# Thirteen modulation chunks moved from TensorE to VectorE behind the input projections

**Profiler page.** The page is one execution under the profiler, slowest core; times in us unless marked ns, Lnnn a source line. Parts: engine busy times, 40 slices in busy tenths (PEclk is TensorE's granted clock), DMA queues, the critical chain, the costliest instruction groups (busy, mean ns, idle before and its releaser), DMA issues.

```text
span 1577.8 us, 26136 instructions
## 1 busy us (share of the span) xinstructions
PE 1533.6 (97%) x9918; PEld 1035.2 (66%) x9918; DVE 823.4 (52%) x1796; ACT 417.2 (26%) x922; POOL 190.7 (12%) x356
## 2 busy tenths in 40 slices
PE   6999999999999999999999999999999999999996
PEld 4655446766665577788888655556666667788883
DVE  2323524467676676454545721524567766644446
ACT  1322113355554410100000412113455541000001
POOL 0111110000000000212121110210000000122212
PEclk9999999999999999999999999999999999999998
DMA  9642111731001487689898771113711035688884
GB/s 360 200 146 107 54 50 65 227 135 41 15 28 41 140 320 275 221 316 343 328 335 295 285 258 54 54 53 117 243 63 41 15 108 189 229 301 309 318 321 186
DMA packets 103210, 283.50 MB, mean 180 GB/s; under 512 B 18728, under 2 KB 32552, under 8 KB 93352
## 3 DMA queue, kind: packets, MB, share of 16 engines
q1 hardware_dynamic: 91728, 261.03, 46.5%
q0 software_dynamic: 10800, 20.99, 3.5%
q10 hardware_dynamic: 584, 0.14, 0.0%
HBM read 262.52 MB, written 38.53 MB: 191 GB/s over the span
## 4 chain that ended last, share of the span: by engine, by line
PE 90%; DVE 4%; DMA 2%; issue 2%; ACT 1%; POOL 1%; SPq 0%; DVEq 0%; POOLq 0%; ACTq 0%
PE S L1300 18%; PE S L1693 16%; PE B L1466 8%; PE S L1386 8%; PE S L1704 8%; PE PT L1407 5%; PE B L1443 5%; PE B L1321 3%; PE B L1204 3%; PE PT L1618 2%; DMA arena<-in_w_mod 2%; PE S L1321 2%; PE S L1557 1%; PE S L1577 1%; PE PT L1577 1%
## 5 line engine op out<-in xcount | busy, mean ns | idle before, releaser
L1300 PE MATMUL S<-arena 128*128 128x512 f32 (+3 forms) x768 | 296.0, 535 | 2.4 <-ACT arena L962 2.4
L1693 PEld LDWEIGHTS S<-arena 128*128 128x128 f32 x2304 | 263.0, 192 | 17.2 <-issue 17.2
L1693 PE MATMUL S<-arena 128*128 128x128 f32 x2304 | 263.5, 275 | 0.0
L1300 PEld LDWEIGHTS S<-arena 128*128 128x128 f32 x768 | 139.9, 190 | 122.6 <-issue 102.3
L1069 ACT ACTIVATE arena<-S,nmax 128x768 f32<-128x768 f32 (+1 forms) x200 | 154.8, 778 | 144.9 <-DVE nmax L2190 120.7
L2190 DVE TENSOR_REDUCE nmax<-S 128x1 f32<-128x768 f32 (+1 forms) x168 | 133.2, 826 | 70.6 <-PE S L1386 60.5
L1466 PE MATMUL B<-arena 128*128 128x512 f32 x320 | 153.7, 602 | 0.6 <-DVE arena L2248 0.5
L1386 PE MATMUL S<-arena 64*128 64x256 f32 (+5 forms) x624 | 135.2, 472 | 2.2 <-ACT arena L1069 2.2
L1407 PEld LDWEIGHTS PT<-cst,arena 128*128 128x128 f32 x768 | 86.9, 141 | 65.3 <-issue 51.9
L1704 PE MATMUL S<-arena 128*128 128x512 f32 x288 | 129.5, 592 | 0.0
L1407 PE MATMUL PT<-cst,arena 128*128 128x128 f32 x768 | 114.5, 278 | 5.2 <-issue 4.0
(11 more groups left out here) (325 smaller groups left out, 1752.6 us busy)
## 6 DMA issues: line engine op xcount, KB each, us to landing
arena<-in_w_mod SPq DMA_DIRECT2D x24, 2048.0 KB, 10.7
arena<-in_moe_w_gate SPq DMA_DIRECT2D x36, 1024.0 KB, 7.3
arena<-in_moe_w_up SPq DMA_DIRECT2D x36, 1024.0 KB, 9.0
arena<-in_moe_w_down SPq DMA_DIRECT2D x36, 1024.0 KB, 5.2
arena<-in_w_in SPq DMA_DIRECT2D x6, 2048.0 KB, 8.0
arena<-y SPq DMA_DIRECT2D x20, 512.0 KB, 5.9
arena<-mod SPq DMA_DIRECT2D x16, 512.0 KB, 7.0
arena<-in_tokens SPq DMA_DIRECT2D x12, 512.0 KB, 9.8
```

Source lines behind the costliest of these rows:

```text
L1300: mm = pe.matmul(ubank[u % 4][:, c0:PANEL_W[p]], hT[:, k, t * P:(t + 1) * P], panel[p][:, k, c0:], start=k == 0, stop=k == KT - 1)
L1693: mm = pe.matmul(to, wgu[b][:, w, k * DE + h * P:k * DE + (h + 1) * P], XT[b][:, k, :], start=k == 0, stop=k == KT - 1)
```

**Timings so far.**

| | before |
|---|---|
| median of 3 runs | 1576.59 us (1574.71 to 1581.21) |
| the profiled execution | 1579.66 us, its span 1577.8 us |
| TensorE (PE) busy | 1533.6 us, 97% |
| VectorE (DVE) busy | 823.4 us, 52% |
| ScalarE (ACT) busy | 417.2 us, 26% |
| GpSimd (POOL) busy | 190.7 us, 12% |
| chain that ended last | PE 90%, DVE 4%, DMA 2%, issue 2% |

**Computes.**

```python
for l in range(DEPTH):
    mod = jax.nn.silu(c) @ w_mod[l] + b_mod[l]          # (1, 1024) @ (1024, 6144)
    mod_c = jax.nn.silu(c_ctx) @ w_mod[l] + b_mod[l]
    sh1, sc1, g1, sh2, sc2, g2 = jnp.split(mod[:, None, :], 6, axis=-1)
    sh1c, sc1c, g1c, sh2c, sc2c, g2c = jnp.split(mod_c, 6, axis=-1)
    h = modulate(rms_norm(x, norm_mix[l]), sh1, sc1)     # needs chunks 0 to 3
    hc = modulate(rms_norm(xc, norm_mix[l]), sh1c, sc1c)
    u, uc = h @ w_in[l], hc @ w_in[l]                    # split among four attention mixers
    ...
    x = x + g1 * (mixers @ w_out[l])
    h2 = modulate(rms_norm(x, norm_ffn[l]), sh2, sc2)
    x = x + g2 * moe_ffn(h2, ...)                        # 16 experts, top 2, one shared
    # the context stream does the same in layer 0 alone (g1c, sh2c, sc2c, g2c)
```

**Patch.** Chunks 4 to 9 of layer 0 and 4 to 10 of layer 1 are summed over the 8 rows of k on VectorE, for both conditioning vectors in layer 0 and for one in layer 1: a multiply and seven multiply-adds of 128 partitions x 512 elements for each vector. A few of these follow VectorE's own work of each unit. What is left, the sum over 128 partitions, is done on TensorE by a matmul per quarter and vector with a column of ones as stationary operand (`pick`). Chunk 10 of layer 0 and 11 of layer 1 are multiplied as before at the opening of attention, and chunk 11 of layer 0 inside it. Loads wait for VectorE's sums (`mod_acc`); in layer 0 chunks 4 to 10 all go into `slot[2]`, in layer 1 they alternate between buffers.

```diff
-MODS_AT = {3: 4, 6: 5, 9: 6}
+MODS_AT = {5: 4, 8: 5, 11: 6, 14: 7, 17: 8, 20: 9}
-FAR_STEPS = {4: 8, 6: 9, 7: 10, 9: 11}
-MODS_LATE = {u + 2: n for u, n in MODS_AT.items()}
+V_MODS = (range(4, 10), range(4, 11))
+V_MOD_AT = [{u: [] for u in range(NTU)} for _ in range(DEPTH)]
+for _i in range(2 * KT * len(V_MODS[0])):
+    V_MOD_AT[0][1 + 3 * (_i // 16) + _i % 16 * 3 // 16].append((V_MODS[0][_i // 16], _i % 16 // 2, _i % 2))
+for _i in range(KT * len(V_MODS[1])):
+    V_MOD_AT[1][_i // 3 if _i < 48 else 18 + (_i - 48) // 3].append((V_MODS[1][_i // KT], _i % KT, 0))
+MODS_LATE = {4: 4, 7: 5, 9: 6, 12: 7, 15: 8, 17: 9, 22: 10}
+AT_OPENING = (NMCH - 2, NMCH - 1)
+FAR_AT = ({9: 11}, {})
...
-        mod_w = [[slot[0], slot[2], mod_w2, mod_w3] + [slot[2]] * 6 + [mod_w2, slot[2]],
-                 mod_late + [slot[1], mod_w5, slot[2], mod_w5] + [slot[2]] * 2 + [mod_w2, slot[2], mod_w2]]
+        mod_w = [[slot[0], slot[2], mod_w2, mod_w3] + [slot[2]] * 7 + [mod_w2],
+                 mod_late + [slot[1], mod_w5, slot[2], mod_w5, slot[2], mod_w5] + [slot[2]] * 3]
...
-                def mod_load(l, n, free):
+                def mod_load(l, n, free, taken=0):
+                    if taken:
+
+                        sp.wait_ge(s["mod_acc"], taken)
...
-                    for n in range(5, 7):
-                        mod_load(0, n, n)
+                    mod_load(0, 5, 0, 1)
                     win_load(0, 2, T)
+                    mod_load(0, 6, 0, 2)
...
-                    mod_load(0, 7, 7)
+                    mod_load(0, 7, 0, 3)
                     win_load(0, 3, 2 * T)
+                    mod_load(0, 8, 0, 4)
+                    mod_load(0, 9, 0, 5)
...
                     win_load(0, 4, 3 * T)
+                    mod_load(0, 10, 0, 6)
...
                     mod_load(1, 5, 0)
+                    mod_load(1, 6, 0, 7)
                     win_load(1, 2, T)
-                    for n in range(6, 8):
-                        mod_load(1, n, n - 1)
+                    mod_load(1, 7, 0, 8)
+                    mod_load(1, 8, 0, 9)
+                    mod_load(1, 9, 0, 10)
                     win_load(1, 3, 2 * T)
+                    mod_load(1, 10, 0, 12)
                     win_load(1, 4, 3 * T)
+                    mod_load(1, 11, 0, 13)
...
+                def mod_sum(l, n, bank):
+
+                    pe.wait_ge(s["mod_acc"], len(V_MODS[0]) * l + n - 3)
+                    for r in range(2 - l):
+                        for q in range(4):
+                            mm = pe.matmul(bank[32 * q:32 * q + 32, 0:MODQ], pick[:, 1 - r:33 - r], mod_acc[n][:, r, q * MODQ:(q + 1) * MODQ],
+                                           start=r == 0, stop=r == 1 - l)
                     mm.then_inc(s["mod_mm"], 1)
...
                         if mod is not None and not half:
                             pe.wait_ge(s["mod_row"], NMCH * l + mod)
-                            mod_product(l, mod, B6)
+                            mod_sum(l, mod, B6)
...
-                pe.wait_ge(s["mod_row"], NMCH * l + FAR)
-                mod_product(l, FAR, B6)
+                pe.wait_ge(s["mod_row"], NMCH * l + AT_OPENING[l])
+                mod_product(l, AT_OPENING[l], B6)
...
-                    if n in FAR_STEPS:
-
-                        pe.wait_ge(s["u_evac"], min(UNIT0[l] + NTU + 6, UNIT0[l + 1]) if n < 5 else UNIT0[l + 1])
-                        pe.wait_ge(s["mod_row"], NMCH * l + FAR_STEPS[n])
-                        mod_product(l, FAR_STEPS[n], B7)
+                    if n in FAR_AT[l]:
+
+                        pe.wait_ge(s["u_evac"], UNIT0[l + 1])
+                        pe.wait_ge(s["mod_row"], NMCH * l + FAR_AT[l][n])
+                        mod_product(l, FAR_AT[l][n], B7)
...
+                def mod_part(n, k, r):
+
+                    acc, w = mod_acc[n][:, r, :], mod_w[l][n][:, k, :]
+                    if k == 0:
+                        which, count = mod_in(l, n)
+                        dve.wait_ge(s[f"mod_w_in{which}"], count)
+                        if n == 10:
+                            dve.wait_ge(s["hT_tr"], 2 * T)
+                        elif n >= 6:
+                            dve.wait_ge(s["mod_mm"], NMCH * l + n - 1)
+                        ins = dve.tensor_scalar(acc, w, cs[:, k, r:r + 1], None, ALU.mult)
+                    else:
+                        ins = dve.scalar_tensor_tensor(acc, w, cs[:, k, r:r + 1], acc, ALU.mult, ALU.add)
+                    if k == KT - 1 and r == 1 - l:
+                        ins.then_inc(s["mod_acc"], 1)
+                    else:
+                        prep_ch.done(ins).sync()
...
                     if 0 <= u - 19 < T:
                         diff_apply(u - 19)
+                    for n, k, r in V_MOD_AT[l].get(u, []):
+                        mod_part(n, k, r)
```

More of the change, by code:

```diff
@@ L227, in program @@
         cs = sb("cs", [P, KT, 32])
+        pick = sb("pick", [P, 33])
         modcol = sb("modcol", [P, 2, 2, KT])
@@ L249, in program @@
         last_sq, last_rs = rsum[:, 0:TL], rinv[:, 0:TL]
-        ARENA = 49928
+        ARENA = 49900
         arena = sb("arena", [P, ARENA])
@@ L318, in program @@
         assert take.at[0] <= QKV_END + 6 * 352 + 3 * 384 + 2 * 768 + 2 * 384
+        take = region(WIN_END + (SL_DK + 1) * NTOK)
+        acc_0, acc_1 = take(2, MCH), take(2, MCH)
+        assert take.at[0] <= WIN_END + (SL_DQ + 2) * NTOK
+        acc_last = arena[:, XT_START + 2 * D - 832:XT_START + 2 * D - 832 + MCH].unsqueeze(1)
+        mod_acc = {n: (acc_0, acc_1)[n % 2] for n in range(4, 10)}
+        mod_acc[10] = acc_last
         take = region(0)
@@ L471, in program @@
                  "xa_in", "scored", "neg_max", "exp_done", "rinv_ready", "comb_done", "p_tr", "pt_v", "pt_s", "pv_done", "o_v", "o_s",
-                 "v_o", "d_stat", "d_rs", "rinv_wide", "d_fin", "op_mm", "res_mul", "x1_ready", "x1_sq",
+                 "v_o", "d_stat", "d_rs", "rinv_wide", "d_fin", "op_mm", "res_mul", "x1_ready", "mod_acc",
                  "h2_scaled", "h2_ready", "x1_stored", "h2_stored", "s_g2_in",
@@ L696, in _ @@
                     small_load(0)
-                    sp.wait_ge(zeros_set, 3)
+                    sp.wait_ge(zeros_set, 4)
                     sp.dma_start(rel_d.rearrange("o (a c) -> (o a) c", a=P), relpad).then_inc(rel_step, 16)
-                    for n in range(5, 7):
-                        mod_load(0, n, n)
+                    mod_load(0, 5, 0, 1)
                     win_load(0, 2, T)
+                    mod_load(0, 6, 0, 2)
                     sp.wait_ge(rel_step, 16)
@@ L744, in _ @@
                         sp.dma_start(qk[96:P, to, SEQ:NTOK], qk[rows, SL_DK + i // 2, SEQ:NTOK]).then_inc(copies_in, 16)
-                mod_load(l, 8, 8)
+                sp.wait_ge(s["u_mm"], UNIT0[l + 1])
                 if l == 0:
[L747 to L753, removed]
+                    mod_load(0, 11, 0)
                 for kv in range(2):
@@ L757, in _ @@
                 sp.dma_start(wout[:, 2:4, :], A["w_out"][l][2 * P:4 * P, :].rearrange("(k p) n -> p k n", p=P)).then_inc(s["wout_in"], 16)
-                mod_load(l, 11, 10)
-                sp.wait_ge(s["mod_mm"], NMCH * (l + 1) - l)
+                sp.wait_ge(s["mod_mm"], NMCH * (l + 1) - (1 - l))
                 sp.dma_start(wout[:, 4:KT, :], A["w_out"][l][4 * P:D, :].rearrange("(k p) n -> p k n", p=P)).then_inc(wout_late_in, 16)
@@ L936, in _ @@
             act.activation(ctmp[:, :, :], csrc[:, :, :], ACT.Exp, scale=-1.0).then_inc(s["small_exp"], 1)
-            act.wait_ge(zeros_set, 2)
+            act.wait_ge(zeros_set, 3)
             for r in range(2):
@@ L1100, in x1_square @@
                     act.wait_ge(s["x1_ready"], g(t) + 1)
-                    act.activation(h2b, xb, ACT.Square, scale=D ** -0.5, accum_out=h2s[:, 0:1]).then_inc(s["x1_sq"], 1)
+                    act.activation(h2b, xb, ACT.Square, scale=D ** -0.5, accum_out=h2s[:, 0:1]).then_inc(s["small_exp"], 1)
                 nt = tiles_of(l)
@@ L1205, in mod_product @@
                                            start=k == 0, stop=k == KT - 1)
+                    mm.then_inc(s["mod_mm"], 1)
+                def mod_sum(l, n, bank):
[4 more added lines that the diff above has]
+                                           start=r == 0, stop=r == 1 - l)
                     mm.then_inc(s["mod_mm"], 1)
@@ L1317, in nb_unit @@
                     if n == 6:
-                        pe.wait_ge(s["mod_row"], NMCH * l + FAR_STEPS[4] + 1)
+                        pe.wait_ge(s["mod_row"], NMCH * l + 11)
                     w0 = P * i + (256 if kind == "k" else 0)
@@ L1850, in x1_rstd @@
                 def x1_rstd(t):
-                    pool.wait_ge(s["x1_sq"], g(t) + 1)
+                    pool.wait_ge(s["small_exp"], g(t) + 3 + l)
                     pool.tensor_tensor(h2s[:, 1:2], h2s[:, 0:1], eps8[:, 0:1], ALU.add).then_inc(s["g_x"], 1)
@@ L1953, in _ @@
```

(15 more changed lines are left out.)

**Forecast.** The prediction took TensorE to bound both projection stages. Bursts removed (-24.7 us) and small sums added (+2.6 us) gave -22 us; +12 us of stalls made it -10 us: 1566 us, range 1554 to 1580.

**Effect.** Slower: a run takes 1.0% more time than it did.

The changed kernel took 1594.0 us (median of 4 runs, 1592.59 to 1596.41) against 1576.8 us before: a ratio of 1.0103, 95% interval 1.0087 to 1.0119. It is 17 us slower where 10 us less had been forecast. The profiled executions differ by 13.0 us (spans 1577.8 and 1590.8), and it is those 13.0 us that the traces can explain.

A forecast was written before the change was run, and what follows sets the result against it.

The forecast's parts named there:

- -22 us of TensorE work: Whole kernel: 13 bursts removed save 24.7 us, small sums add 2.6 us; 1554.6 us if VectorE follows.
- +12 us of stalls: Layer 0's projections: five chunk changes use up about 10 us of slack and stall TensorE by some 12 us.
- TensorE bounds the projections and a burst there is 1.9 us on the path: Both projection stages: TensorE always busy; a burst of 64 matmuls holds it 1.96 or 1.95 us, next projection right behind.
- Layer 0's loads through one buffer show, about 12 us: Layer 0, chunks 4 to 10: each load waits for the previous chunk, delaying VectorE and stalling TensorE some 12 us.
- 4 us of multiplies and 4.3 us of other work a unit: Layer 0's grouped-query part: VectorE's added multiplies, about 4 us, beside its own 4.3 us, in units of 7.2 us.
- Layer 1 needs three multiplies per unit and has other buffers, so it should give back its whole 12 us: Layer 1: three multiplies per unit take 2.3 us, loads have other buffers, so its whole 12 us is saved.
- A small sum costs 0.2 us: TensorE, both layers: 8 or 4 small matmuls per chunk at 0.03 us plus filling, 2.6 us in all.
- Nearly all 13 bursts are on the path: TensorE, six bursts in layer 0 and seven in layer 1: removing them saves 24.7 us, nearly all on the path.
- The strongest way to the slower side: Layer 0: all five loads show by 6 us each, 30 us of stalls against 22 saved, 1585 us; slower side 0.11.

**Why the prediction was wrong.**

The forecast was 1566 us, 10 us faster, from -22 us of TensorE work and +12 us of stalls. The kernel took 1594.0 us for 1576.8.

**The main cause: VectorE came late in both projection stages, and TensorE, which had no wait for VectorE there before, stood for it.** In the profiled execution it waited 10.4 us for VectorE in layer 0's projections and 10.9 in layer 1's, and the clock lowered behind the two long stalls cost 2.4 and 1.8 us more: 25.5 us together, nearly as much as the 13 bursts that went had taken (26.2 us). The sums that came in their place took 5.9 us more. Runs that undo parts of the change bear this out. Without the reloads of the shared buffer layer 0's projections took 207.2 us instead of 218.2. With layer 0's part of the change undone the whole kernel took 1583.0 us instead of 1594.0, and with layer 1's first two chunks also back on TensorE 1578.4 (its ratio to the kernel before is 0.9994, 0.9984 to 1.0004).

**"TensorE bounds the projections and a burst there is 1.9 us on the path": right.** Before the change TensorE had no wait for VectorE in these stages, and each burst there held it for 1.88 us.

**"Layer 0's loads through one buffer show, about 12 us": right in cause and near in size.** VectorE stood 29.1 us in five waits for weights, and TensorE lost 10.4 us of waits and 2.4 of clock. The forecast took the multiplies only as load that makes the waits worse, and that holds: with the waits for weights gone and all 96 multiplies kept, only 1.7 us of waits at differential attention and 0.2 elsewhere remained. With half the multiplies and all the loads the stage also fell, to 206.3 us. The two share one slack: VectorE's rounds in the grouped-query part came every 8.07 us for the 7.2 us of a unit on TensorE. The forecast's own figures, 4 us of multiplies and 4.3 us of other work a unit, come to more than 7.2 us too. Layer 0 as a whole still lost more than forecast, 10.3 us in its projections and attention for about 2: the dearer sums and the bursts in attention, both below, are nearly 5 us of that.

**"Layer 1 needs three multiplies per unit and has other buffers, so it should give back its whole 12 us": this step failed, and it alone turns the sign.** It was reasoned from the average load of a unit and not from the first unit. In layer 1 VectorE evicts all six transposed input tiles before its loop over units begins. It was done with them at 919.1 us and did the eight multiplies of chunk 4 from 920.6 to 926.6; TensorE was to sum that chunk inside unit 4, and had come there at 917.7. It waited 9.0 us. Summing two units later didn't help (193.1 us for 192.2 in that stage): the stall moved to the next need, since the weights of chunk 5 held VectorE until 933.4. That load waited for no multiply; the sync engine, which issues in program order, came to it only at 923.6 us. With layer 1's first two chunks given back to TensorE the stage took 186.1 us for 192.2. Layer 1's projections lost 10.3 us; its attention gave 7.0 back. Net +3.3 us for a forecast of -12: a miss of 15 us, more than the 13.0 by which the profiled execution was slower.

**"A small sum costs 0.2 us": too low.** The sums took 0.57 us (layer 0) and 0.36 us (layer 1), 5.9 us in all for 2.6. The forecast counted 8 and 4 matmuls at a burst's pace of 0.03 us; but that pace is the one of the 64 instructions of a burst, for which the program has 32 matmul calls, and the 8 and 4 calls of a sum are 16 and 8 instructions in the trace. At 1.88 / 64 us each they would take 0.47 and 0.24 us, so most of the miss is the count, and 0.1 us a sum is left for being short.

**"Nearly all 13 bursts are on the path": too high for the seven that stood in attention.** They had taken 14.9 us there, and the two stages gave back 3.2 + 7.0 = 10.2 us. TensorE's waits for ScalarE's exponentials in the two attention stages grew from 3.2 to 10.1 us: bursts had filled them. With layer 0's bursts put back, its part of these waits fell from 4.5 to 1.7 us, as before.

**The clock was left out**: the stalls that the forecast itself expected are followed by slow matmuls (a unit of 9.40 us for 7.03 behind an idle of 6.9 us), which adds about a third to that stall.

The terms summed: -26.2 (bursts) + 5.9 (sums) + 21.3 (waits for VectorE) + 4.2 (clock) + 6.9 (waits for ScalarE) - 4.0 (waits for a load and for issue in attention that went) - 1.1 (opening) = 7.0 us of the 13.0. The other 6.0 us lie in many small differences between groups, and no run assigns them.

The strongest way to the slower side that the forecast named, five loads showing by 6 us each (1585 us), has layer 0 alone losing, and that was only a part: with layer 0 undone and layer 1 as changed, the kernel still took 1.0026 times what it took before, 3 to 4 us more, where the forecast had layer 1 give 12 us back.

**What to carry to other kernels.**

Work moved to an engine that is half idle is free only if that engine is never late with what the busy one needs next. So follow that engine's program order from the first unit of a stage on (when is it free at all, when is the first result wanted?), and not its mean load. A chain "read out, load, read again" through one buffer puts much of the load's time to landing into that engine's order (29.1 us for five loads here), where it adds to the work and uses up the same slack. And a short piece of work that fills a wait elsewhere gives back less than its own length when it goes.

**What the runs showed of the hardware.**

- TensorE's clock fell even after some short idle times. After an idle of 1.7 us, in the kernel without reloads, a unit of 7.03 us took 8.49, with a granted clock of 0.59 from 196 to 200 us; after 6.9 us of idle, in the changed kernel, 9.40; after 9.0 us, 48 matmuls took 16.03 us for 14.25. After an idle of 1.0 us in the changed kernel the next unit took its 7.03. So these longer stalls of TensorE cost more than their length.
- GpSimd's tiny operations took up to 3.6 times as long while VectorE multiplied. The step of the grouped-query normaliser on 128x6 elements took 195 to 205 ns in all its 12 runs before and 707 ns in the median after. The seven of 707 to 709 ns lay beside a multiply-add of VectorE (the one at 160.66 us, for example), four that lay beside no VectorE instruction took 196 to 207:

```profile
L1847 POOL TENSOR_TENSOR gqa_m<-gqa_m,halfs x12: 196/707/709, 144.1 to 1039.2; 128x6 f32<-128x6 f32 x12
```

The Trainium skill, page "GPSIMD Engine Reference", section "Specifications", says that the two engines share their ways to SBUF and collide when VectorE runs an instruction with two SBUF inputs. The multiply-add reads weights and running sum from there, so this row agrees. It had no price that shows in layer 0: with all multiplies kept and only the loads gone, TensorE no longer waited at the rounds behind this step.
- Sixteen instructions on 32 output partitions took 0.57 us and eight took 0.36, where a burst of 64 took 1.88: 36 and 45 ns each for 29.
